# Fox attention: VectorE adds each key's gate term from tiles that GpSimd spreads out of single rows

**Profile.** How to read it: one execution, slowest core, us unless ns; L and a number is a source line. 1 busy time by engine, 2 the same in 40 slices (tenths; PEclk the granted TensorE clock), 3 DMA queues, 4 the chain that set the end, 5 groups by cost and what they waited for, 6 DMA issues and landing times.

```text
span 393.7 us, 5149 instructions; the slowest of 8 cores (393.1 to 393.7 us)
## 1 busy us (share of the span) xinstructions
PE 388.1 (99%) x2037; PEld 316.7 (80%) x2037; DVE 261.5 (66%) x306; ACT 215.1 (55%) x265; POOL 56.4 (14%) x53
## 2 busy tenths in 40 slices
PE   7999999999999999999999999999999999999997
PEld 6788868888888888888887788897567888888895
DVE  2660032646998224659259976878777999999982
ACT  3656742620132442241577675447739998787850
POOL 1042450020603202656010000100000000000000
PEclk9999999999999999999999999999999999999999
DMA  6999743231111125620525769898599999999931
GB/s 158 322 340 322 227 81 120 98 107 55 54 53 55 53 55 171 181 103 0 160 108 191 237 223 310 260 337 272 173 292 317 322 328 347 327 331 317 347 121 53
DMA packets 24440, 78.06 MB, mean 198 GB/s; under 512 B 4024, under 2 KB 5276, under 8 KB 24416
## 3 DMA queue, kind: packets, MB, share of 16 engines
q1 hardware_dynamic: 22984, 76.31, 58.8%
q10 hardware_dynamic: 1032, 0.86, 1.6%
q0 software_dynamic: 400, 0.55, 0.8%
HBM read 77.12 MB, written 0.53 MB: 197 GB/s over the span
## 4 chain that ended last, share of the span: by engine, by line
PE 92%; ACT 3%; DVE 2%; DMA 2%; issue 1%; SPq 0%; ACTq 0%
PE PS L490 7%; PE PS L491 7%; PE PS L492 7%; PE PS L936 5%; PE PS L934 5%; PE PS L935 5%; PE PS L503 4%; PE PS L504 4%; PE PS L505 4%; PE PS L558 4%; PE PS L802 3%; PE PS L559 3%; PE PS L566 3%; PE PS L791 3%; PE PS L793 3%; PE PS L792 3%
## 5 line engine op out<-in xcount | busy, mean ns | idle before, releaser
L1011 ACT ACTIVATE W_hi<-W_raw 128x1024 fp32r<-128x1024 f32 x113 | 116.0, 1056 | 65.2 <-PE PS L492 17.8
L471 DVE TENSOR_TENSOR W_lo<-W_raw,W_hi 128x1024 fp32r<-128x1024 f32 x104 | 123.2, 1227 | 37.7 <-ACT W_hi L1011 37.4
L490 PE MATMUL PS<-W_hi,actT_hi 128*128 128x512 f32 x128 | 49.9, 390 | 0.0
L491 PE MATMUL PS<-W_lo,actT_hi 128*128 128x512 f32 x128 | 49.8, 389 | 0.0
L492 PE MATMUL PS<-W_hi,actT_lo 128*128 128x512 f32 x128 | 49.8, 389 | 0.0
L471 POOL TENSOR_TENSOR W_lo<-W_raw,W_hi 128x1024 fp32r<-128x1024 f32 x9 | 23.1, 2570 | 100.0 <-ACT W_hi L1011 99.9
L934 PE MATMUL PS<-W_hi,h_hi 128*128 128x512 f32 (+1 forms) x96 | 36.6, 382 | 0.0
L936 PE MATMUL PS<-W_hi,h_lo 128*128 128x512 f32 (+1 forms) x96 | 35.7, 372 | 0.0
L935 PE MATMUL PS<-W_lo,h_hi 128*128 128x512 f32 (+1 forms) x96 | 35.7, 371 | 0.0
L492 PEld LDWEIGHTS PS<-W_hi,actT_lo 128*128 128x128 f32 x128 | 24.0, 188 | 5.0
L490 PEld LDWEIGHTS PS<-W_hi,actT_hi 128*128 128x128 f32 x128 | 24.0, 188 | 5.0
(11 more groups left out here) (244 smaller groups left out, 684.1 us busy)
## 6 DMA issues: line engine op xcount, KB each, us to landing
W_raw<-w_slots SPq DMA_DIRECT2D x125, 512.0 KB, 9.0
xT<-x_by_dim SPq DMA_DIRECT2D x6, 512.0 KB, 12.4
X_first<-x SPq DMA_DIRECT2D x5, 512.0 KB, 19.0
X_more<-x SPq DMA_DIRECT2D x3, 512.0 KB, 19.8
xT<-x_by_dim SPq DMA_DIRECT2D x3, 256.0 KB, 7.1
W_raw<-w_slots SPq DMA_DIRECT2D x2, 256.0 KB, 5.1
rstd_bc<-rstd_row ACTq DMA_DIRECT2D x1, 512.0 KB, 5.2
x_own<-x SPq DMA_DIRECT2D x1, 512.0 KB, 8.6
```

What stands on the lines that cost most here:

```text
L471: return engine.tensor_tensor(lo, raw(n), hi.bitcast(F32), ALU.subtract)
L490: pe.matmul(PS[:, t, :], actT_hi[:, k, tok], hi[:, cols], start=k == 0, stop=False)
L491: pe.matmul(PS[:, t, :], actT_hi[:, k, tok], lo[:, cols], start=False, stop=False)
L1011: act.activation(parts(n)[0], raw(n), ACT.Copy).then_inc(hi_set, 1)
```

**Starting point.**

- time, median of 3 runs: 397.02 us (396.61 to 416.91)
- time of the profiled execution: 395.48 us
- its span, first to last instruction: 393.7 us (cores 393.1 to 393.7)
- TensorE busy: 388.1 us (99%), granted clock 1.00
- VectorE busy: 261.5 us (66%)
- ScalarE busy: 215.1 us (55%)
- GpSimd busy: 56.4 us (14%)
- moved by DMA: 78.06 MB, mean 198 GB/s

**Computes.**

```python
def fox_attention(q, k, v, logf):
    B, S, H, d = q.shape
    scale = d ** -0.5
    c = jnp.cumsum(logf, axis=1).transpose(0, 2, 1)
    ...
        s = jnp.einsum('bqhd,bkhd->bhqk', qi, k).astype(jnp.float32) * scale
        s = s + ci[..., :, None] - c[:, :, None, :]
        q_pos = bi * Q_BLOCK + jnp.arange(Q_BLOCK)
        s = jnp.where(k_pos[None, :] <= q_pos[:, None], s, -jnp.inf)
        p = jax.nn.softmax(s, axis=-1).astype(v.dtype)
        return jnp.einsum('bhqk,bkhd->bqhd', p, v)
```

**Modification.** The products with sel and cK go, and with them both tiles and the additions of the mask on VectorE. Instead ScalarE's queue stores the eight rows of rows_u to HBM (c_row), GpSimd loads four of them at a time into partitions 0, 32, 64 and 96 of gate_stage, spreads one row over 128 partitions for each head (partition_broadcast), and adds the causal mask to its last 128 columns. There are two such tiles, bias0 and bias1. VectorE's row_max is then a tensor_tensor_reduce: it adds scores and tile, multiplies by -1, writes the result over the scores, and takes the minimum; the exponential has scale -1. The load of x_own moves behind four loads of weights.

```diff
                     pe.wait_ge(qT_set, 2)
-                    pe.wait_ge(sel_set, 5)
-                    pe.wait_ge(cK_lo, 2)
                     pe.wait_ge(kT_lo_set, 3)
                 else:
                     pe.wait_ge(kT_lo_set, j + 1)
@@ -693,14 +696,11 @@
                     for q_t, k_t in ((qT_hi, kT_lo), (qT_lo, kT_hi), (qT_hi, kT_hi)):
                         for odd in range(2):
                             dims = slice(odd * FOX_DIM, (odd + 1) * FOX_DIM)
-                            pe.matmul(PS[:, 2 + 2 * odd + i, :], q_t[dims, j, :], k_t[dims, j, keys],
-                                      start=q_t is qT_hi and k_t is kT_lo, stop=False)
-                    for odd in range(2):
-                        dims = slice(odd * FOX_DIM, (odd + 1) * FOX_DIM)
-                        last = pe.matmul(PS[:, 2 + 2 * odd + i, :], sel[dims, 2 * j + odd, :], cK[dims, keys],
-                                         start=False, stop=True)
-                        if i == 1:
-                            last.then_inc(score_mm, 1)
+                            ends = q_t is qT_hi and k_t is kT_hi
+                            last = pe.matmul(PS[:, 2 + 2 * odd + i, :], q_t[dims, j, :], k_t[dims, j, keys],
+                                             start=q_t is qT_hi and k_t is kT_lo, stop=ends)
+                            if i == 1 and ends:
+                                last.then_inc(score_mm, 1)
...
+            act.dma_start(c_row, rows_u[ROW_FA:ROW_FA + FOX_HEADS, :]).then_inc(c_stored, 16)
...
-            act.wait_ge(cK_zero, 1)
-            fox_rows = slice(ROW_FA, ROW_FA + FOX_HEADS)
-            for odd in range(2):
-                first = odd * FOX_DIM
-                act.activation(cK[first:first + FOX_HEADS, :], rows_u[fox_rows, :], ACT.Copy).then_inc(cK_hi, 1)
...
-                act.activation(prob[:, h % 2, :], banks(2 + 2 * (h % 2), 2), ACT.Exp, bias=nmax[:, h:h + 1],
+                act.activation(prob[:, h % 2, :], banks(2 + 2 * (h % 2), 2), ACT.Exp, bias=nmax[:, h:h + 1], scale=-1.0,
...
-            for odd in range(2):
-                first = odd * FOX_DIM
-                dve.wait_ge(cK_hi, odd + 1)
-                dve.tensor_tensor(cK[first + 32:first + 32 + FOX_HEADS, :], rows_u[ROW_FA:ROW_FA + FOX_HEADS, :],
-                                  cK[0:FOX_HEADS, :].bitcast(F32), ALU.subtract).then_inc(cK_lo, 1)
...
-            def mask_own(h):
-
-                own_keys = PS[:, 3 + 2 * (h % 2), HALF - P:HALF]
+            def row_max(h):
+
+                negated = banks(2 + 2 * (h % 2), 2)
+                dve.wait_ge(bias_set, h + 1)
                 dve.wait_ge(score_mm, h + 1)
-                dve.tensor_tensor(own_keys, own_keys, mask_fox[:], ALU.add).then_inc(masked, 1)
-
-            def row_max(h):
-
-                dve.wait_ge(masked, h + 1)
-                dve.tensor_reduce(nmax[:, h:h + 1], banks(2 + 2 * (h % 2), 2), AX_X, ALU.max,
-                                  negate=True).then_inc(nmax_set, 1)
+                dve.tensor_tensor_reduce(out=negated, in0=negated, in1=key_bias[h % 2][:], scale=-1.0, scalar=-MASKED * 1e8,
+                                         op0=ALU.add, op1=ALU.min, accum_out=nmax[:, h:h + 1]).then_inc(nmax_set, 1)
 
             for j in range(FOX_PAIRS):
-                mask_own(2 * j)
-                mask_own(2 * j + 1)
                 row_max(2 * j)
                 row_max(2 * j + 1)
...
+            def stage_gates(first):
+                for i in range(4):
+                    pool.dma_start(gate_stage[32 * i:32 * i + 1, :], c_row[first + i:first + i + 1, :]).then_inc(stage_in, 16)
+
+            pool.wait_ge(c_stored, 16)
             pool.wait_ge(k_sum, TT)
-            pool.memset(cK[:].bitcast(F32), 0.0).then_inc(cK_zero, 1)
+            stage_gates(0)
...
-            pool.wait_ge(cK_lo, 2)
             pool.wait_ge(gate_turn, 1)
             pool.memset(vb[:, :, :, ML_DIM:ML_DIM + 1], 1.0).then_inc(edges_set, 1)
-            pool.wait_ge(sel_set, 4)
             pool.wait_ge(pass_mm, 8 * len(PASSES))
-            pool.tensor_copy(sel[:], sel8[:].unsqueeze(2).to_broadcast([P, FOX_HEADS, P])).then_inc(sel_set, 1)
+            for h in range(FOX_HEADS):
+                if h:
+                    pool.wait_ge(bias_set, h)
+                if h >= 2:
+                    pool.wait_ge(nmax_set, h - 1)
+                pool.wait_ge(stage_in, 16 * 4 * (h // 4 + 1))
+                pool.partition_broadcast(key_bias[h % 2][:], gate_stage[32 * (h % 4):32 * (h % 4) + 1, :]).then_inc(bias_cast, 1)
+                pool.wait_ge(bias_cast, h + 1)
+                own_keys = key_bias[h % 2][:, OWN * P:SEQ]
+                pool.tensor_tensor(own_keys, own_keys, mask_fox[:], ALU.add).then_inc(bias_set, 1)
+                if h == 3:
+                    stage_gates(4)
...
-            sp.wait_ge(score_mm, FOX_HEADS)
-            sp.dma_start(x_own[:], tiles[OWN]).then_inc(x_own_in, 16)
             for n in range(EXT_FROM + EXT_EARLY, N_SLOTS):
+                if n == X_OWN_AT:
+                    sp.wait_ge(nmax_set, FOX_HEADS)
+                    sp.dma_start(x_own[:], tiles[OWN]).then_inc(x_own_in, 16)
                 load(n)
```

More of the change, by code:

```diff
@@ L151 @@
 EXT_EARLY = sum(len(v) for v in EXT_AFTER.values())
+X_OWN_AT = EXT_FROM + RAW_EXT
 RAW_BEFORE = [next((m for m in range(n - 1, -1, -1) if RAW_AT[m] == RAW_AT[n]), None) for n in range(N_SLOTS)]
@@ L254, in hybrid_block @@
         g_k_col = sb("g_k_col", [P, 1])
-        sel8 = sb("sel8", [P, FOX_HEADS])
+        sb("gap_sel", [P, FOX_HEADS])
         g_ffn_col = sb("g_ffn_col", [P, KT])
@@ L285, in hybrid_block @@
         with ExitStack() as t6:
-            cK = sb("cK", [P, SEQ], F32R, where=t6)
+            gate_stage = sb("gate_stage", [P, SEQ], where=t6)
             qT_hi = sb("qT_hi", [P, FOX_PAIRS, P], F32R, where=t6)
@@ L354, in hybrid_block @@
                     inv_rows = sb("inv_rows", [FOX_HEADS, P], where=used)
+                with ExitStack() as used:
+                    bias1 = sb("bias1", [P, SEQ], where=used)
                 x2 = sb("x2", [P, D_MODEL], where=late)
@@ L364, in hybrid_block @@
             with ExitStack() as used:
-                sel = sb("sel", [P, FOX_HEADS, P], F32R, where=used)
+                bias0 = sb("bias0", [P, SEQ], where=used)
             t_gb = sb("t_gb", [P, D_MODEL], where=own)
@@ L372, in hybrid_block @@
         M_row = nc.dram_tensor("M_row", (ML_HEADS, P), F32, kind="Internal").ap()
+        c_row = nc.dram_tensor("c_row", (FOX_HEADS, SEQ), F32, kind="Internal").ap()
+        key_bias = (bias0, bias1)
         def banks(a, n):
@@ L430, in hybrid_block @@
         ml_mm, down_mm = sem("ml_mm"), sem("down_mm")
-        sel_set, cK_zero, cK_hi, cK_lo = sem("sel_set"), sem("cK_zero"), sem("cK_hi"), sem("cK_lo")
+        c_stored, bias_set = sem("c_stored"), sem("bias_set")
+        stage_in, bias_cast = sem("stage_in"), sem("bias_cast")
         wo_mm = sem("wo_mm")
         score_mm, nmax_set, prob_set, probT_mm = sem("score_mm"), sem("nmax_set"), sem("prob_set"), sem("probT_mm")
-        masked = sem("masked")
         probT_even, probT_odd = sem("probT_even"), sem("probT_odd")
@@ L1123, in _ @@
                            scale=0.5).then_inc(qb_tanh, 1)
-            act.wait_ge(cK_zero, 1)
-            fox_rows = slice(ROW_FA, ROW_FA + FOX_HEADS)
-            for odd in range(2):
-                first = odd * FOX_DIM
-                act.activation(cK[first:first + FOX_HEADS, :], rows_u[fox_rows, :], ACT.Copy).then_inc(cK_hi, 1)
             for n in range(FIRST["ob"], FIRST["ob"] + 3):
                 split_hi(n)
-            act.wait_ge(cK_lo, 2)
+            act.wait_ge(c_stored, 16)
             for t in range(TT):
@@ L1771, in _ @@
             lo(*unit("ka"))
[L1773 to L1779, removed]
             lo(*unit("qa0", 0, 2))
```

**Outcome.** New time over old: 1.2247, so slower.

| | before | after |
|---|---|---|
| time, median | 396.81 us (4 runs) | 486.31 us (4 runs, 484.52 to 487.56) |
| ratio, 95% interval | | 1.2247 [1.2205, 1.2289] |
| time of the profiled execution | 395.48 us | 486.88 us |
| its span | 393.7 us | 485.0 us |
| matmuls | 2037 | 2021 |

The kernel is slower by 89.5 us. The experiments ran on other occasions: the kernel before itself took 418.19 us beside the first four and 414.97 us beside the last two. Each variant is compared with the kernel before of its own series; the changed kernel ran in neither, so its 89.5 us come from its own. The granted clock was lower there than the 1.00 of the kernel before in the table, and in all but one run of the first series one die was over 1% slower than the other, so from that series only differences far above 1% are read.

A forecast was written before the change was run, and what follows sets the result against it. The prediction took TensorE to bound the kernel where the change acts: 397.0 - 1.8 us for the removed products = 395.2 us, plus 0.3 us for VectorE slowing beside GpSimd, gave 395.5 us, range 393.8 to 400.0 us.

The forecast's parts named there:

- TensorE bounds the stage: Fox stage: TensorE works 6.81, then 7.00 of 7 us, idle only a few tenths before the first transposes.
- The products that go are worth 1.8 us: TensorE, Fox stage: 16 cK products go; two together hold the chain 0.23 us, so 8 x 0.23 = 1.8 us.
- the first pair of heads: Chain over VectorE there: two masks of 0.41 us go before the maximum, so this pair gains 0.4 us, not more.
- The maximum with the addition costs as much as the old one: VectorE: the new addition with a minimum takes 1.2 us, the old maximum took 1.22 us, so the same.
- GpSimd's work is off the path: GpSimd: spread plus mask 1.5 to 3 us; first two may start about 199 us, wanted at 208 us; adds nothing.
- The strongest way to the slower side: GpSimd: a spread takes about 8 us, later pairs' second tiles come 9 us late, about 422 us; over 2% slower 0.09.
- VectorE slows down beside GpSimd: VectorE, full in 212 to 219 us, seems to slow down beside GpSimd; 0.3 us added to the kernel.

The follow-up runs named there:

- the first four: Changed kernel with mask by select 417.99 us, mask on VectorE 417.47, two spreads then two masks 455.96, memset for the spread 416.14; kernel before 418.19.
- the last two: Changed kernel with mask by select, repeated, 413.86 us, and with mask on VectorE, repeated, 415.30 us; kernel before 414.97 us.

**Why the prediction was wrong.**

**The main cause.** GpSimd pays for each change between the spread and the addition of the mask, and the prediction of 395.5 us had no term for it. The changed kernel lets GpSimd alternate between the two, the spread of a row over the partitions and the addition, eight times each. Each change costs GpSimd 5.8 to 11.0 us in which it does nothing: 108.6 us of the 125.2 us that its work takes, and TensorE waits 82.0 us for the softmax behind it. With the mask made by a select and all else as in the change, the kernel took 417.99 us beside 418.19 us for the kernel before. With two spreads and then two masks, so half as many changes, it lost 37.8 us instead of 89.5 us. With VectorE adding the mask, so that GpSimd only spreads, it took 417.47 us, and with a memset in place of the spread, ahead of the same addition, 416.14 us, both beside 418.19 us.

The built program counts the changes. An instruction named PseudoReloadLibraryIndex stands 16 times in the stage of the changed kernel, 8 times with two spreads and two masks, once with the select or with the mask on VectorE, and not at all with the memset. The traces show one gap fewer, 15, 7, 0 and 0, as the first change hides behind a wait of 20 us for TensorE, and none with the memset.

The Trainium skill, GPSIMD Engine Reference, section 2.1 "Instruction dispatch", says that the first call of freshly loaded code pays about 6 us, with no visible instruction in the profile. The gaps ahead of a spread, 5.8 to 7.2 us, agree with it; those ahead of an addition, 6.7 to 11.0 us, are longer.

**TensorE bounds the stage: right for the kernel before, and lost with the change.** It was busy 7.00 of 7 us there between 212 and 219 us. After, it is busy 2.97 of 15 us between 215 and 230 us, and the chain runs over GpSimd.

**The products that go are worth 1.8 us: the mechanism was right, the size too large.** 16 matmuls went, 2037 to 2021. In the variant with the select, so without the gaps, the Fox stage is 0.4 to 1.2 us shorter at the full clock, by core and trace (40.9 to 41.7 against 42.1 us). Where it is 1.2 us shorter, the first pair of heads gains 0.33 us, where 0.4 was forecast, and the second only 0.14 us where two times 0.23 us were due, since there the chain runs over VectorE, which works without a pause from the copy of the transposed probabilities to the next maximum. The whole kernel's ratio to the kernel before was 0.9982 [0.9961, 1.0002], so no gain is established.

**The maximum with the addition costs as much as the old one: right.** 1233 ns against 1216 ns.

**GpSimd's work is off the path: this step failed.** The prediction gave 1.5 to 3 us for a spread with its mask, from the time of writing a tile, let the first two start at 199 us and wanted them by 208 us, and so put GpSimd's work at nothing. The two operations do take 1.30 + 0.44 = 1.74 us. What it left out is what lies between them: a head's turn is about 16 us (from 198.9 to 215.0 us for the first), of which 14.4 us are the two gaps. The first tile stood at 209.1 us and the second only at 224.4 us. The prediction reasoned from durations of single operations as if an engine's order of kinds were free.

**The strongest way to the slower side, a spread of about 8 us and 422 us in all, had the shape but not the size.** The prediction gave 0.09 to being over 2% slower, and its strongest way there, tiles that come late, is the way it went. But the spread is short. The cost sits on both sides of it, so a pair of heads takes GpSimd some 32 us and not about 17 (two spreads of 8 us and their masks), and it grows with the changes, not with the spreads; every pair is late, the first too. That made 486 us.

**VectorE slows down beside GpSimd, put at 0.3 us for the kernel: seen, and not always small.** An operation of VectorE on two 128x1024 tiles in SBUF, such as the low part of a weight slot, took 1.21 to 1.23 us by itself. With the mask made by a select on GpSimd such operations took 1.31 us in the second pair of heads, and from the copy of the transposed probabilities to the next maximum VectorE needed 5.12 us where the kernel before needed 5.33 us: of the 0.40 us that its two masks had taken, 0.2 us were lost again. In the third pair, beside spreads as well, one took 1.65 us in one trace of this kernel and two took 1.93 and 2.16 us in the other, whose stage gained only 0.5 us. GpSimd pays too: its select took 0.29 us while VectorE was idle or read PSUM, and 0.94 to 1.19 us beside one of these operations. The Trainium skill, GPSIMD Engine Reference, section 1 "Specifications", says that GpSimd shares its SBUF interfaces with VectorE, with contention for VectorE's instructions that have two SBUF inputs; these are such instructions, and the trace agrees.

**The granted clock, which the prediction left aside, adds little.** In the holes TensorE's clock falls to 0.50, that is 1.2 GHz. But the chain runs over GpSimd there; only 2.9 us of the 91.3 us by which the span grew lie behind the last maximum.

**Open.** That GpSimd loads code in the gaps is a reading: the name of the bare instruction says so and all runs fit, but no trace shows the load. Between 217.0 and 223.5 us and between 317.0 and 323.0 us, both inside a gap ahead of an addition, the trace has no DMA packet at all. Why the gap is longer ahead of the addition than ahead of the spread, no run shows. Part of its variation goes with the transfers of weights: over the 8 cores of the changed kernel's trace the 32 gaps ahead of the addition for the second head of a pair have no DMA traffic and last 6.6 to 7.7 us, while the 32 ahead of that for the first head, all with traffic, last 6.6 to 11.0 us. No run separates the traffic from the place in the pair.

**What to carry to other kernels.**

Before a loop on GpSimd mixes an operation that moves data across partitions with an ordinary one, look at the built program: here each bare instruction between them was worth 5.8 to 11.0 us, while the two operations took 1.30 and 0.44 us. Other pairs of kinds have to be looked up or measured one by one. Keep one kind in a stretch, make the second operation with one that needs no change (here a select for an addition, which took back the whole loss), or put the change ahead of a long wait, as the first one here, which cost nothing. And when products are taken from an engine that is the bound by a few tenths, ask which engine is next in line: here VectorE kept 0.3 us of the 0.46 us due in the second pair.

**What the runs showed that was not expected.**

- A change between the spread and the addition on GpSimd costs 5.8 to 7.2 us towards the spread and 6.7 to 11.0 us towards the addition; a spread of 1024 f32 over 128 partitions mostly only 1.30 us, and up to 2.09 us where VectorE worked beside it. A memset beside the addition, or a select beside the spread, costs no change (0.08 and 0.16 us between them).
- Side by side, GpSimd and VectorE slow each other in single operations by far more than a tenth: on GpSimd a 128x128 addition took 0.46 us and 1.43 us, a select 0.29 us and 0.94 us; on VectorE a 128x1024 low part took 1.22 us and up to 2.16 us, and a 128x128 addition of a mask 0.29 us and 1.13 us.
- A mask of 128x128 on VectorE between the two maxima of a pair is not free although it takes only 0.3 us: in the first pair the second transposes follow the first by 1.47 us in place of 1.18 us, and the stage takes 42.3 to 42.4 us in place of 40.9 to 41.7 us.
